# Loads behind a small wait: moving four small loads, pairing two channel tiles by halves, and applying a norm's factors at a drain

### Which function is being tuned?

```python
h = rms_norm(x, norm_mix_w)
qa, ka, va, z, xbc, dt_raw, qs, ks, vs, gate_logits = split_cols(h @ w_in)
# mixer B
xbc = silu(causal_depthwise_conv(xbc, conv_w, conv_b))
xs, bm, cm = split(xbc, [1024, 1280])                     # 1024 features of xs, two groups of 512
y = ssd_chunked_scan(xs, dt, a, bm, cm) + d_skip * xs
y = y * silu(z)
yg = y.reshape(b, l, 2, 512)
yg = yg * rsqrt(mean(yg * yg, axis=-1) + EPS)             # one factor per token and group
ob = yg.reshape(b, l, 1024) * norm_w
# join
merged = gates[0] * (oa @ wo_a) + gates[1] * (ob @ wo_b) + gates[2] * (oc @ wo_c)
x = x + merged @ w_merge
h = rms_norm(x, norm_ffn_w)
x = x + square(relu(h @ w_ff1)) @ w_ff2
return rms_norm(x, final_norm_w)
```

### What does the change do?

- **Small loads.** The wait for `y_products` 3 and the four small loads stand behind piece 50 instead of piece 42.
- **Last two channel tiles.** Tiles 6 and 7 are made in halves of the input features: lower half of 6, `x_turn` 5, lower half of 7, upper half of 6, upper half of 7. Pieces 44 and 45 wait for both lower halves. The drain (scaling out of PSUM) and the convolution become two steps, and the steps of mixer B behind the tiles are put in another order among `uc` and `ua`.
- **The norm's factors.** y is turned as it is. `ub` keeps the two groups of features apart, in the two halves of its PSUM bank, and its drain multiplies each by its group's factor: four operations instead of two. The factors are made meanwhile: the square on ScalarE, four small operations of VectorE that lay the means out by token and group, one power on GpSimd.

The same number of matmuls, pieces and bytes is left. In the new plan pieces 51 and 52 have their slots exchanged; all others keep theirs.

The hunks are, in order: the plan; the piece behind which the small loads stand; the lower halves' wait on SyncE; `y_norm` on GpSimd; the drain of `ub` and `y_norm` on VectorE; `x_half` and `y_turn` on TensorE.

```diff
 def put(c, *after, first=()):
     steps.append(("drain", c))
+    if tiles[c][0] in ("xs", "xbc"):
+        steps.append(("conv", c))
     steps.extend(after)
...
-    put(xs[6], ("silu", 8), ("x_turn", 5))
-    put(xs[7], ("silu", 9), first=[("x_turn", 6)])
-    own(uc, 0, ("y_sum", 0), ("y_products", 2))
-    own(uc, 1, ("x_turn", 7))
-    own(ua, 0, ("y_products", 3), ("y_sum", 1))
+    then(("x_half", (xs[6], 0)), ("x_turn", 5), ("x_half", (xs[7], 0)), ("x_half", (xs[6], 1)), ("drain", xs[6]),
+         ("conv", xs[6]), ("silu", 8), ("x_half", (xs[7], 1)), ("drain", xs[7]))
+    own(uc, 0, ("x_turn", 6), ("conv", xs[7]), ("silu", 9), ("y_products", 2), ("y_sum", 0), ("x_turn", 7))
+    own(uc, 1, ("y_products", 3), ("y_sum", 1))
+    own(ua, 0, ("drain", uc), ("y_turn", 0), ("y_norm", 0))
     own(ua, 1)
-    drain(uc, ("y_norm", 0), ("y_turn", 0))
     drain(ua)
...
-FINAL_ROWS_AFTER = TILES[tile_of("merge")][2][3]
+FINAL_ROWS_AFTER = TILES[tile_of("ff1", 1)][2][3]
...
-                         "window_half": (window_half, 1), "split": (pe_done, LAST_STEP[SPLIT[-2]] + 1), "state": (y_product, 4)}
+                         "window_half": (pe_done, LAST_WINDOW - 1), "split": (pe_done, LAST_STEP[SPLIT[-2]] + 1), "state": (y_product, 4)}
...
                 elif kind == "y_norm":
-                    g.wait_ge(y_squares, 1)
-                    own(g.tensor_scalar(stat[:, 18:19], stat[:, 16:17], 1.0 / 512, EPS, ALU.mult, ALU.add))
-                    g.tensor_tensor(stat[:, 18:19], stat[:, 18:19], minus_half[:, :], ALU.pow).then_inc(y_rstd, 1)
+                    g.wait_ge(y_means, 1)
+                    g.tensor_tensor(stat[:, 18:20], stat[:, 18:20], minus_half[:, :].broadcast_to([P, 2]),
+                                    ALU.pow).then_inc(y_rstd, 1)
...
                     elif what == "ub":
+                        o = ub[:, cols]
+                        v.wait_ge(y_rstd, 1)
                         v.wait_ge(*tile_done(k))
+                        own(v.tensor_scalar(o, BANKS[b][:, 0:256], stat[:, 18:19], None, ALU.mult))
+                        v.scalar_tensor_tensor(out=o, in0=BANKS[b][:, 256:512], scalar=stat[:, 19:20], in1=o, op0=ALU.mult,
+                                               op1=ALU.add).then_inc(bank_read[b], 1)
                         v.wait_ge(*tile_read("gb"))
-                        v.scalar_tensor_tensor(out=ub[:, cols], in0=gates[GATE["gb"]][:, cols], scalar=1.0,
-                                               in1=BANKS[b][:, 0:256], op0=ALU.add, op1=ALU.mult).then_inc(bank_read[b], 1)
                         v.wait_ge(*tile_read("ub", i))
-                        v.tensor_tensor(merged[:, cols], merged[:, cols], ub[:, cols], ALU.add).then_inc(merged_made, 1)
+                        own(v.scalar_tensor_tensor(out=o, in0=gates[GATE["gb"]][:, cols], scalar=1.0, in1=o, op0=ALU.add,
+                                                   op1=ALU.mult))
+                        v.tensor_tensor(merged[:, cols], merged[:, cols], o, ALU.add).then_inc(merged_made, 1)
...
                 elif kind == "y_norm":
-                    v.wait_ge(y_rstd, 1)
-                    v.tensor_scalar(y[:, :], y[:, :], stat[:, 18:19], None, ALU.mult).then_inc(y_normed, 1)
+                    v.wait_ge(y_squares, 1)
+                    for g2 in range(2):
+                        for half in range(2):
+                            i = v.tensor_scalar(stat[64 * half:64 * half + 64, 18 + g2:19 + g2],
+                                                stat[64 * g2:64 * g2 + 64, 26:27], 1.0 / 512, EPS, ALU.mult, ALU.add)
+                    i.then_inc(y_means, 1)
...
+                elif kind == "x_half":
+                    c, q = k
+                    if q == 0:
+                        bank_free(c)
+                    window_product(BANKS[BANK[c]], TILES[c][2][0], TILES[c][1] % 2, 4 * q, 4 * q + 4).then_inc(pe_done, 1)
...
                 elif kind == "y_turn":
-                    pe.wait_ge(y_normed, 1)
+                    pe.wait_ge(y_made, 2)
```

More of the change, by code:

```diff
@@ L216 @@
 PIECES, TILES, STEPS = plan()
-MAIN = [s for s in STEPS if s[0] in ("v_half", "tile", "own")]
+MAIN = [s for s in STEPS if s[0] in ("v_half", "x_half", "tile", "own")]
 def main_tile(step):
@@ L227, in pieces_of @@
     used = TILES[c][2]
-    if step[0] == "tile":
+    if step[0] in ("tile", "x_half"):
         return used
@@ L267 @@
 SPLIT = [k for what, k in STEPS if what == "split"]
-FREE_FROM = {"start": -1, "window": LAST_WINDOW, "window_half": LAST_WINDOW - 0.5, "split": LAST_STEP[SPLIT[-2]], "dt": main_before(("dt", 0)) - 1,
+FREE_FROM = {"start": -1, "window": LAST_WINDOW, "window_half": LAST_WINDOW - 2, "split": LAST_STEP[SPLIT[-2]], "dt": main_before(("dt", 0)) - 1,
              "scored": main_before(("sb_scores", 1)) - 1, "summed": main_before(("sb_cum", 1)) - 1,
@@ L418, in build @@
         weights_hi = sem("weights_hi")
-        window_half = sem("window_half")
         lo_vec = sem("lo_vec")
@@ L447, in build @@
             sem(n) for n in ("conv_tap", "conv_sum", "conv_silu", "xs_turned", "xw_made", "cb_product", "cb_ready"))
-        y_product, y_made, y_squares, y_rstd, y_normed, y_turned, y_scaled = (
-            sem("y_" + n) for n in ("product", "made", "squares", "rstd", "normed", "turned", "scaled"))
+        y_product, y_made, y_squares, y_means, y_rstd, y_turned, y_scaled = (
+            sem("y_" + n) for n in ("product", "made", "squares", "means", "rstd", "turned", "scaled"))
         merged_made = sem("merged_made")
@@ L757, in _ @@
                     a.wait_ge(y_made, 2)
-                    a.activation(y_sq[:, :], y[:, :], ACT.Square, accum_out=stat[:, 16:17]).then_inc(y_squares, 1)
+                    a.activation(y_sq[:, :], y[:, :], ACT.Square, accum_out=stat[:, 26:27]).then_inc(y_squares, 1)
                 elif kind == "m_turn":
@@ L887, in _ @@
                         v.tensor_tensor(tok[ci % 2][:, :], BANKS[b], rrow[:, :], ALU.mult).then_inc(bank_read[b], 1)
-                        v.wait_ge(conv_tap, ci + 1)
-                        conv_rest(ct, xsT[ci % 2][:, :], tok[ci % 2][:, :], 0, T, conv_sum)
                     elif what == "ff1":
@@ L894, in _ @@
                         v.tensor_scalar(fr[i % 2][:, :], BANKS[b], 0.0, None, ALU.max).then_inc(bank_read[b], 1)
+                elif kind == "conv":
+                    what, i, _ = TILES[k]
+                    ct = i if what == "xs" else 8 + i
+                    ci = CONV_ORDER.index(ct)
+                    v.wait_ge(conv_tap, ci + 1)
+                    conv_rest(ct, xsT[ci % 2][:, :], tok[ci % 2][:, :], 0, T, conv_sum)
                 elif kind == "c_turn":
@@ L1107, in pair_product @@
                 cols = slice(256 * i, 256 * i + 256) if narrow else slice(0, 512)
+                first = 256 * part if what == "ub" else 0
                 if part == 0:
@@ L1117, in pair_product @@
                         k = PIECES[n][5] + kk
-                        begins = part == 0 and kk == 0 and (x == 0 or what == "qq") and (what != "ff2" or i == 0)
-                        ends = n == used[-1] and kk == PIECES[n][2] - 1 and (what != "ff2" or i == 3)
+                        begins = ((part == 0 or what == "ub") and kk == 0 and (x == 0 or what == "qq")
+                                  and (what != "ff2" or i == 0))
+                        ends = (n == (mine if what == "ub" else used)[-1] and kk == PIECES[n][2] - 1
+                                and (what != "ff2" or i == 3))
                         for h in range(2):
@@ L1124, in pair_product, with window_product @@
                                 w = shaped(raw[SLOTS[n][0]], n)[:, kk, 512 * h + cols.start:512 * h + cols.stop]
-                            m = pe.matmul(dst[OWN * h:OWN * h + OWN, 0:cols.stop - cols.start], tokens(k), w,
+                            m = pe.matmul(dst[OWN * h:OWN * h + OWN, first:first + cols.stop - cols.start], tokens(k), w,
                                           start=begins, stop=ends)
                 m.then_inc(pe_done, 1)
-            def window_product(dst, n, j, last):
+            def window_product(dst, n, j, k0=0, k1=KT):
                 hi, lo = shaped(w_hi[HI_SLOTS[n][0]], n), shaped(w_lo[SLOTS[n][0]], n)
                 cols = slice(P * j, P * j + P)
-                for kk in range(KT):
+                for kk in range(k0, k1):
                     if j == 0 and kk % 4 == 0:
@@ L1138, in window_product @@
                                       stop=kk == KT - 1 and x == 2)
-                    if last and kk == KT // 2 - 1:
-                        m.then_inc(window_half, 1)
                 return m
@@ L1209, in _ @@
                     if what in ("ks", "xs", "xbc"):
-                        m = window_product(dst, used[0], i % 2, CLOSED[k] == LAST_WINDOW)
+                        m = window_product(dst, used[0], i % 2)
                     else:
```

### What did one profiled run look like?

The page is one execution under the profiler, slowest core; times in us unless marked ns, Lnnn a source line. Parts: engine busy times, 40 slices in busy tenths (PEclk is TensorE's granted clock), DMA queues, the critical chain, the costliest instruction groups (busy, mean ns, idle before and its releaser), DMA issues.

```text
span 314.6 us, 3562 instructions; the slowest of 8 cores (310.7 to 314.6 us)
## 1 busy us (share of the span) xinstructions
PE 281.4 (89%) x1439; PEld 164.0 (52%) x1439; DVE 122.1 (39%) x218; ACT 83.8 (27%) x119; POOL 18.6 (6%) x48
## 2 busy tenths in 40 slices
PE   0599999999999999999999999699999899878682
PEld 0478744766577675586788883365332233222110
DVE  1796262245545724368677647511101000000002
ACT  2463540163756446331414211000000100000001
POOL 1001283000101100000000000000000000000000
PEclk9999999999999999999999999988888888868887
DMA  6999919998999479999992400299999999999971
GB/s 132 318 362 326 336 48 282 306 326 308 289 282 259 154 226 265 300 329 346 339 328 86 133 0 2 67 316 344 335 348 344 346 334 350 354 334 324 309 234 33
DMA packets 13104, 82.25 MB, mean 261 GB/s; under 512 B 1528, under 2 KB 2336, under 8 KB 3744
## 3 DMA queue, kind: packets, MB, share of 16 engines
q1 hardware_dynamic: 13008, 81.89, 80.7%
q10 hardware_dynamic: 80, 0.13, 0.1%
HBM read 81.75 MB, written 0.27 MB: 261 GB/s over the span
## 4 chain that ended last, share of the span: by engine, by line
PE 54%; issue 35%; DVE 3%; DMA 3%; ACT 2%; POOL 1%; SPq 0%; POOLq 0%; ACTq 0%
PE pj L1137 25%; PE pj L1125 11%; PE pj L1202 6%; DMA raw<-weights 3%; PE pj L1150 2%; PE mx L1337 1%; PE mx L1270 1%; PE mx L1278 1%; PE mx L1346 1%; PE mx L1283 1%; DVE xsT L794 1%; PE mx L1296 1%; PE mx L1222 1%; PE mx L1328 1%; POOL stat L596 1%
## 5 line engine op out<-in xcount | busy, mean ns | idle before, releaser
L1137 PE MATMUL pj<-hH,w_hi 128*128 128x512 f32 x112 | 45.2, 404 | 0.0
L1137 PE MATMUL pj<-hH,w_lo 128*128 128x512 f32 x112 | 43.8, 391 | 0.0
L1137 PE MATMUL pj<-hL,w_hi 128*128 128x512 f32 x112 | 43.7, 390 | 0.0
L1125 PE MATMUL mx<-raw,fT 128*64 128x512 f32 x128 | 36.3, 706 | 5.7 <-DMA raw<-weights 4.2
L1125 PE MATMUL pj<-raw,h2T 128*64 128x512 f32 x128 | 36.3, 725 | 3.2 <-DMA raw<-weights 2.6
L1125 PE MATMUL pj<-raw,hown 128*64 128x512 f32 x160 | 36.5, 598 | 0.0
L815 DVE TENSOR_TENSOR w_lo<-raw,w_hi 128x1024 fp32r<-128x1024 f32 x22 | 26.3, 1233 | 11.2 <-ACT w_hi L657 11.2
L794 DVE SCALAR_TENSOR_TENSOR xsT<-tok,cols,xsT 128x509 f32<-128x509 f32 (+2 forms) x30 | 22.5, 750 | 10.2 <-ACT xsT L643 9.5
L1137 PEld LDWEIGHTS pj<-hH,w_hi 128*128 128x128 f32 x112 | 21.0, 188 | 7.6 <-issue 3.6
L1125 PEld LDWEIGHTS pj<-raw,h2T 128*64 128x64 f32 x128 | 10.7, 159 | 26.9 <-issue 24.6
L1125 PEld LDWEIGHTS mx<-raw,fT 128*64 128x64 f32 x128 | 9.6, 154 | 28.7 <-issue 20.6
(11 more groups left out here) (250 smaller groups left out, 310.2 us busy)
## 6 DMA issues: line engine op xcount, KB each, us to landing
raw<-weights SPq DMA_DIRECT2D x73, 1024.0 KB, 18.4
xin<-x_window SPq DMA_DIRECT2D x4, 512.0 KB, 10.8
raw<-weights SPq DMA_DIRECT2D x4, 512.0 KB, 10.2
trev<-rel_rows SPq DMA_DIRECT2D x2, 128.0 KB, 13.0
x_own<-x_own SPq DMA_DIRECT2D x2, 128.0 KB, 3.2
wrow<-final_norm_w SPq DMA_DIRECT2D x2, 128.0 KB, 4.7
wdt<-w_dt SPq DMA_DIRECT2D x1, 128.0 KB, 18.6
out<-yout SPq DMA_DIRECT2D x1, 128.0 KB, 2.4
```

Source lines behind the costliest of these rows:

```text
L1125: m = pe.matmul(dst[OWN * h:OWN * h + OWN, 0:cols.stop - cols.start], tokens(k), w, start=begins, stop=ends)
L1137: m = pe.matmul(dst, w[:, kk, cols], h[:, kk, :], start=kk == 0 and x == 0, stop=kk == KT - 1 and x == 2)
```

### How long did it take before?

| | |
|---|---|
| median of 3 runs | 316.32 us (315.7 to 316.9) |
| the profiled execution | 316.31 us |
| its slowest core, span | 314.6 us (the eight: 310.7 to 314.6) |
| TensorE busy | 281.4 us, 89% of the span |
| VectorE, ScalarE, GpSimd busy | 39%, 27%, 6% |
| loads | 82.25 MB, mean 261 GB/s |

### What was expected?

Loads bounded the kernel, paused by SyncE's wait for y_products 3 ahead of piece 43. From 316.3 us, 19.5 came off for earlier loads and 0.2 was added for the drains: 297.0, range 293 to 307.

### What happened to the run time?

Faster: a run takes 6.1% less time than it did.

The changed kernel took 297.04 us (median of 4 runs, 296.73 to 297.35) against 316.07 us before (4 runs on the same chip): a ratio of 0.9394, 95% interval 0.9371 to 0.9418. The forecast was 297.0. The profiled execution took 297.27 us; its slowest core is core 2, with a span of 295.5 us.

A forecast was written before the change was run, and what follows sets the result against it.

The forecast's parts named there:

- Small loads: SyncE's load stream from piece 44 on starts at 184.7 us and ends at 285.5 against 305.0, 19.5 us earlier.
- 0.2 for the drains: Drains of ub, now four operations, make m_turn wait 0 to 0.15 us each; 0.2 us added to the total.
- case A: The loads set the end of the run: 297.0 us, own range 293 to 299, chance 0.52.
- The two tiles together: The last tile's lower half ends at 182.8 instead of 185.5 us, so pieces 44 and 45 go out 2.6 us earlier.
- case C: x_turn 5 or the chain from tile 6's late drain slips and y is late: 305 to 309 us, chance 0.05.
- The norm's factors: Between y and ub, 0.85 us lost and 1.3 won: ub starts 0.4 us earlier; square, means and power cost nothing.
- case B: TensorE bounds the end on cores held at 0.81 clock: 305.0 us, 303.3 without a stretch partly at 1.2 GHz; chance 0.36.
- TensorE as the next bound: From ub on, TensorE's chain ends at 283.6 us at clock 1.00, where loads bind by 4 us; at 0.81 TensorE binds.
- D: Loads stay held because a buffer behind piece 50 comes free late, so no gain: 315 to 317 us, chance 0.03.
- E: One core's clock falls further in the tail, mean below 0.72, making the run slower: 328 us at 0.65; chance 0.04.

The follow-up runs named there:

- the last repeat: The changed kernel measured again with nothing altered, against the kernel before on the same chip: ratio 0.9382, 296.45 us.

### Why the prediction came out

**Small loads.** The mechanism was right. The dates forecast for the queue were 175, 182.9, 188.3, 197.6 and 199; they came at 174.95, 183.07, 188.51, 197.67 and 198.93. The last wait for a load was to end near 286 and ended at 287.05. Saved 18.6 where 19.5 was worked out. Terms of the sum are off by little: the stream had a dip of about 4 us at part load that 3.2 us a piece did not hold (82 and 269 GB/s where 325 followed), and from 246 us on it ran at 344 GB/s, faster than that price. The small loads cost about 1.2 us (4 us at 236 instead of 340 GB/s), against 1.6. That moving them alone gives all but some 3 us was confirmed: 299.6.

That the time came out at 297.04 against 297.0 is in part luck. From 314.6 the sum took off 19.5 and added 0.2 for the drains: a span of 295.3, and 295.5 was measured. The loads gave 0.9 less than the 19.5. The 0.2 was not paid: with the loads as the bound, a wait of TensorE is covered, which the prediction's own case A should have said. And 0.5 came from behind the last wait (8.98 us before, 8.45 after), most of it because the last eight matmuls took 1.94 us where core 1 of before, at its lower clock, took 2.33.

**The two tiles together.** The gain of 2.6 us was right within the noise (2.8 to 3.7, with the norm's part in it, which measured nothing). The dates of the y chain were right at full clock: y made at 200.27 against 200.4. What was missed is the clock. With the small loads put back, the gaps of the new order (1.18 us before `y_products` 2 and 1.33 before `x_turn` 7) were followed on three of eight cores by a granted clock of 0.66 to 0.86 and then 0.50 to 0.71, and y came up to 3 us later. This is the place of case C. It costs 0.75% where the small loads wait for it. The changed kernel has the same falls: cores 0, 4 and 7 stood at 0.76 to 0.88 in 192 to 196 us and at 0.70 to 0.81 in 196 to 200, and issued their small loads at 199.67 to 200.46 where the others did at 197.46 to 198.93. They ended at 294.3 to 294.8 us. The slowest core, 2 at 295.5, had kept its clock, so the fall does not set the time of this run. The four others that kept it ended at 292.8 to 293.4; whether the fall costs a core such a us, the runs don't settle.

**The norm's factors.** `ub` starts 0.3 us earlier (0.4 forecast), hidden as said; the norm put back measures the same. The mis-sized term is `m_turn`'s wait for the longer drain: 0 to 0.15 us each was forecast, 0.47 and 0.44 came. A `ub` part does not cover the four operations. It cost nothing only because the loads are later still.

One reading of the prediction is wrong here: not six of the eight cores of before kept 1.00 through 203 to 246 us, but two (3 and 7). The other four that it counts fell to 0.57 to 0.90 in 204 to 208. TensorE had stood still just ahead of it, as on core 1:

```profile
201.85 0.66 PE L1358 MATMUL mx<-ident,y 128*128 128x128 f32 x4 [1.78 <-DVE y L1032]
```

Behind this wait and the one of 0.83 us, `ub` took 6.7 to 7.1 us on six cores. In the changed kernel, which has neither, all eight were granted 1.00 in 204 to 208, and `ub` took 5.35; with the norm put back, which has only the 0.83, all eight had 1.00 as well. The low stretch that case B's 305.0 contains was therefore gone; without it the prediction has 303.3.

**TensorE as the next bound.** Right for cores at 1.00, but the margin of 4 us was mis-sized: it is 7.7. The loads end 1.0 to 1.5 us later than worked out (matmuls till 288.99), and the chain 2.3 us earlier (281.3 against 283.6). Most of the latter was in the row that started the sum: core 4 of before, taken as a core at full clock, had its `ub` at a lower one:

```profile
203.57 7.09 PE L1125 MATMUL pj<-raw,yT 128*64 128x256 f32 x48 [0.83 <-issue]
```

The same 48 matmuls took 5.35 us on core 2 after: 1.7 of the 2.3 us; another 0.5 is its later start (203.57 against 203.04). A mean clock of 0.989 for the core did not show it.

**Case B.** Not what this kernel did in the runs compared, but it exists. The reserve of 7.7 us swallows a lower clock that sets in late: cores at a mean of 0.965 to 0.971 still ended with the others. On core 0 of the last repeat, 205 to 250 us ran at 1.00, and the lower clock began behind it. Single runs took 304.88 (the other order of halves) and 304.81 (two loads less), each with two cores at 0.927 to 0.937 and spans of 302.8 to 303.2 us. That is case B's 305.0. Its size fits, on kernels that differ little from this one and by mean clocks alone, as neither run has a trace. How often it comes the runs don't settle: the changed kernel itself stayed at 297.35 or below in eight runs, and on another chip at 299.4 to 300.0 in three. Its three further runs there, of 318.9 to 321.3 us, lie beyond the stated range of 293 to 307 and are not case B's tail: in a trace of this sort (the run of 19 times the transposes) cores 0 and 1 were granted 0.83 already in 60 to 120 us and 0.81 from 120 to 188. The prediction had no case for them. The peak-current limiter of the Trainium skill ("TensorE: Matmul & The Clock Gate", Part 1) would take a whole die; in level the traces agree (0.81), in extent the profiled executions show pairs of cores (0 and 1 in the last repeat), as before. The mean clocks of single runs show both: all four cores of die 0 at 0.924 to 0.935 in a run of the kernel before and at 0.965 to 0.971 in one of the last repeat, a pair in others, and none in the first four runs of the changed kernel.

**Cases D and E.** D did not occur: the stretches shown from 188.6 to 271 us ran at 325 to 344 GB/s, apart from the 236 where the small loads land, so no buffer behind piece 50 held the stream for long. E needs a mean clock below 0.72 from `ub` to the end; from 205 to 285 us the profiled execution had 1.00 on all eight cores, and in the last repeat the lowest mean of a core over that stretch was 0.92.

### What carries over to other kernels?

A small load that waits for a late result must not stand in a queue ahead of large ones that could go: look at what stands behind a wait, count it in us of stream, and move the wait behind the last issue whose own condition falls earlier. Before rating a change that comes with several parts, ask which of them is on the path once the first is made; here one changed constant gives 16.1 of 19 us, and another part's fall of the clock no longer sets the end. When an order leaves gaps of a us or more on TensorE ahead of a step that others wait for, read the granted clock there on every core, not on the slowest alone.

### What did the runs show of the hardware?

- The granted clock fell after gaps of 1.2 and 1.3 us in an otherwise busy stretch, on some cores and not on others of the same run (0.74 then 0.50 on core 0, 1.00 throughout on core 3), and a few useless matmuls of 1.08 us in each of those gaps kept 1.00 on all eight. In the kernel before, a gap of 0.75 us near the same place left it at 1.00, and those of 1.78 and 0.83 behind y were followed by 0.57 to 0.67 in 204 to 208 us on cores 1, 2 and 4 and by 1.00 on core 3.
- Where the four loads of 128 KB land in the stream, the DMA engines are full at 236 GB/s instead of 340. The loads took a median of 12.1 to 12.2 us from issue to landing; in the kernel before, with next to nothing in the stream, 3.2 to 4.7.
- With all eight cores reading, one core's stream held 344 GB/s for 25 us. A dip that was closed in one place opened again behind the next condition, and nothing was won.
- The level 0.81 came on pairs of cores in the profiled executions, and began at different times: at 211 us on core 1 of before, near 250 on core 0 of the last repeat, before 120 on cores 0 and 1 of the run with 19 times the transposes.
